# Sums of squares as two split passes, in a four-layer transformer kernel on one core

## The chip, the cores and the metric

The kernel runs on one core of one Trainium2 chip, as a single launch. The metric is device time in microseconds (us). The engines that matter here are TensorE (PE in the rows, with its weight loads as PEld), VectorE (DVE), ScalarE (ACT), GpSimd (POOL), and SyncE (SP), which only issues transfers.

## The reference, cut to what matters

The input is 512 tokens of 1024 features. A first block (a sparse indexed attention and a chunked attention side by side) is followed by four layers. Each layer is a norm, a token mixer, an output projection, a second norm and a gated feed-forward net of width 2752 (FFN); a last norm ends the program.

```python
def rmsnorm(x, g):
    xf = x.astype(jnp.float32)
    y = xf * lax.rsqrt(jnp.mean(xf * xf, axis=-1, keepdims=True) + EPS)
    return (y * g.astype(jnp.float32)).astype(x.dtype)

def diff_attention(...):               # layers 0 and 3, 8 heads of 128
    a = p[:, :, 0] - lam_full * p[:, :, 1]
    o = einsum(a, v)
    o = rmsnorm(o, subln) * (1.0 - lambda_init)
```

Layers 0 and 3 mix by difference attention, whose eight heads have a norm of their own; layer 1 by stick-breaking attention; layer 2 by a sliding window.

## The kernel before, in words

Features lie on the 128 partitions and tokens along the free axis, so that a norm needs a sum over partitions. Eight tiles `h[:, k, :]` of 128x512 hold the stream. ACT squares each tile and VectorE adds the squares into `var` (`add_square`, L1571). TensorE then multiplies `var` by a 128x128 matrix of ones (`square_sum`, L525), so that every partition holds the sum, in the PSUM bank `out`. This product is in full float32.

From `out` the chain to the scale `r` is: VectorE `var` (L1613), ACT logarithm and exponential (L1136, L1138), three VectorE steps (L1616 to L1620). TensorE doesn't wait for `r`: it projects the unnormed tiles, and VectorE multiplies by `r` when it takes a result out of PSUM.

Every large product is split: a float32 value is cut into a high part of reduced precision (float32r) and a rest, and `three_passes` (L451) multiplies high by high, high by rest and rest by high, each pass one matmul of 512 columns. The weights come in pieces of 128x2048 through three buffers. SP loads a piece, ACT makes its high part (`split_hi`, L1104), POOL its rest in four instructions (L1055), and TensorE waits for the fourth (`wait_piece`). Each engine follows its own program order, and ACT's order matters here: in a norm it does the logarithm and exponential, and only then, in the stage behind it, the high part of that stage's third piece (number 2).

A piece has two halves (units) of eight groups, one group for each feature tile, and a group is three matmuls. `first_piece` runs seven groups of either half of piece 0, then the last group of half 0, then `square_sum`, then the last group of half 1.

In a mixer the projection is cut into quanta of one group (`Work.fill`), and these are laid between the attention's own steps. For the difference heads there is a loop of eight iterations t (`mix_diff`, L875 on TensorE), in each of which TensorE does the scores of head t (L849) with two quanta behind each of four score pairs, the product with the values of head t-1 (`pv`, L893), six quanta, the sum of squares of head t-1 (`squares`, L899), more quanta up to a number written out in `STARTS`, and the transposes of head t (`turn`, L854). VectorE's order in an iteration is: copy of the head's output to `od` (L1957), scaling of one softmax (L1971), one projection unit taken, the combination of both softmaxes into `e` (L1976), `ov` from the sum (L1983), the normed `od` (L1986), and the next `kt` or `v` taken (L1911, L1905). ACT squares `od` into `sq` (L1395), and takes the logarithm and exponential of `ov` (L1400, L1402).

After head 7, `early_out` runs the output projection on the finished heads; its last groups wait for head 7's low part `ol` (L1961).

In the first norm, `norm_in`, TensorE does 48 matmuls, the sum, four small matmuls for the bias table (L530), and then waits for piece 1. VectorE in that place waits for the constants and does three small steps before its norm.

Of the kernel before, what the change touches and what calls it, by code (L numbers as in the profile page):

```python
# [169 lines left out]
def plan_stages():  # L170
# [11 lines left out]
    def mix(mixer):  # L182
# [5 lines left out]
        if mixer == "diff":  # L188
            t.update(exped=64, rl_ready=8, c1_ready=8, e1_scaled=32, normed=32, o_taken=8, osq_ready=8, osum_done=8,
                     ov_ready=8, oln_ready=8, ors_ready=8, on_ready=8)  # L190
        elif mixer == "stick":
            t.update(absed=16, expabs=16, lned=16, above_ready=16, scanned=64, arg_ready=16)
        else:
            t.update(exped=64, sunk=16, lsum=16, rl_ready=16, normed=64)
        return t

    norm = {"sq_summed": 1, "var_ready": 1, "lnv_ready": 1, "rs_ready": 1, "newton": 2, "r_ready": 1}
    rtok = {"r_turned": 1, "rtok_ready": 1}
# [14 lines left out]
    for l in range(N_LAYERS):  # L213
# [7 lines left out]
                 (f"down{l}", residual(len(DOWN_K), l == N_LAYERS - 1))]  # L221
    plan += [("norm_last", dict(norm)), ("final", {"out_ready": KT})]
    stages, at = {}, {}
# [42 lines left out]
class Memory:  # L266
# [3 lines left out]
    def __init__(self, nc, ctx):  # L270
# [12 lines left out]
        self.ident = self.keep("ident", [P, P])  # L283
        self.ones = self.keep("ones", [P, P])
        self.r = self.keep("r", [P, S])
        self.var = self.keep("var", [P, S])
# [13 lines left out]
        self.sq = self.at("sq", [P, 2, S], sq_at)  # L300
        self.y = self.at("y", [P, S], sq_at)


# [151 lines left out]
def tensor_program(pe, m, st, plan):  # L455
# [13 lines left out]

    def first_piece(b, nb, signal):  # L470

# [12 lines left out]
        for half in range(2):  # L484
            feature_group(slot, half, KT - 1, X[KT - 1], out[half]).then_inc(m[signal], 1)
            if half == 0:
                square_sum(nb)
            yield

    def feature_piece(b, j, xs):  # L490

        wait_piece(b, j)
        slot = b.slot("piece", j, SLOTS)
        for half in range(2):
            wait_unit_free(b, 2 * j + half)
            out = m.ring[b.slot("unit_ready", 2 * j + half, 4)][:]
            for k in range(KT):
                ins = feature_group(slot, half, k, xs[k], out)
            ins.then_inc(m["unit_ready"], 1)

# [19 lines left out]
    X = [(m.xh[:, k, :], m.xl[:, k, :]) for k in range(KT)]  # L520

    def square_sum(nb):

        pe.wait_ge(m["sq_added"], nb.at("sq_added", 0))
        pe.matmul(m.out[:], m.ones[:], m.var[:], start=True, stop=True).then_inc(m["sq_summed"], 1)  # L525

# [257 lines left out]
    def project(b, mixer, nb):  # L784


        yield from first_piece(b, nb, "pu_ready")
        for p, kind in list(enumerate(PIECES_OF[mixer]))[1:]:
# [4 lines left out]
            for half in range(2):  # L793
# [10 lines left out]
                else:  # L804
                    for k in range(KT):
                        ins = feature_group(slot, half, k, X[k], out)
                        if k < KT - 1:
                            yield
# [66 lines left out]
    def mix_diff(b, nb, ob):  # L875
# [21 lines left out]
        def squares(h):  # L897
            pe.wait_ge(m["osq_ready"], b.at("osq_ready", h + 1))
            pe.matmul(m.out[:], m.ones[:], m.sq[:, h % 2, :], start=True, stop=True).then_inc(m["osum_done"], 1)  # L899
        for t in range(TILES):  # L900
# [5 lines left out]
            if t >= 1:  # L906
                pv(t - 1)
            work.fill(6)
            if t >= 1:
# [4 lines left out]
        pv(TILES - 1)  # L914
        work.fill(5)
        squares(TILES - 1)
# [79 lines left out]
    def up(b, nb):  # L996
        for _ in first_piece(b, nb, "unit_ready"):
            pass
        for j in range(1, LAST):
            feature_piece(b, j, X)  # L1000
        wait_piece(b, LAST)
# [94 lines left out]
def scalar_program(act, m, d, st, plan, n_pieces):  # L1096
# [270 lines left out]
    def mix_diff(b, layer):  # L1367
# [5 lines left out]
        for t in range(TILES + 2):  # L1373
# [16 lines left out]
            if 1 <= t < TILES + 1:  # L1390
                h = t - 1
                act.wait_ge(m["o_taken"], b.at("o_taken", h + 1))
                if h >= 2:
                    act.wait_ge(m["osum_done"], b.at("osum_done", h - 1))
                act.activation(m.sq[:, h % 2, :], m.od[h % 3][:], ACT.Square).then_inc(m["osq_ready"], 1)  # L1395
            hi_at(b, "diff", t, 2)
            if 1 <= t < TILES + 1:
# [144 lines left out]
def vector_program(dve, m, st, plan):  # L1542
# [12 lines left out]
    def chain(ins):  # L1555
        own.done(ins)
        own.settle()
# [21 lines left out]
    def first(b):  # L1579
        dve.memset(m.ones[:], 1.0).then_inc(m["set_up"], 1)  # L1580
        for k in range(KT):
# [28 lines left out]

    def norm(b):
        dve.wait_ge(m["sq_summed"], b.at("sq_summed", 1))
        dve.tensor_scalar(m.var[:], m.out[:], 1.0 / D, EPS, ALU.mult, ALU.add).then_inc(m["var_ready"], 1)  # L1613
# [315 lines left out]
    def mix_diff(b, layer):  # L1929
        slot = MIXER[:layer].count("diff")  # L1930
        scale = 1.0 - lambda_init(layer)

        def block(t, j, i):
            return m.e[t % 2][j][:, BLOCK_OFF[i]:BLOCK_OFF[i] + CAUSAL_W[i]]
        take_qk_v(b, 0, -0.125)
        take_qk_v(b, 1, -0.125)
        for t in range(TILES + 2):
# [25 lines left out]
            if t < TILES:  # L1963
# [6 lines left out]
                for i in range(TT):  # L1970
                    dve.tensor_scalar(block(t, 1, i), block(t, 1, i), m.c1[:, i:i + 1], None,  # L1971
                                      ALU.mult).then_inc(m["e1_scaled"], 1)
                take_qk_v(b, 3 * t + 3, -0.125)
                for i in range(TT):
                    dve.wait_ge(m["e1_scaled"], b.at("e1_scaled", TT * t + i + 1))
                    dve.scalar_tensor_tensor(block(t, 0, i), block(t, 0, i), m.rl[:, t % 2, 0, i:i + 1],  # L1976
                                             block(t, 1, i), ALU.mult, ALU.add).then_inc(m["normed"], 1)
            if 1 <= t < TILES + 1:
                h = t - 1
# [412 lines left out]
```

## Time and profile before

| what | value |
|---|---|
| median of 3 runs | 2755.92 us (2753.28 to 2756.44) |
| the profiled execution | 2751.82 us, its span 2750.0 us |
| TensorE busy | 2671.9 us, 97% |
| VectorE, ACT, POOL busy | 1477.1, 1130.8, 1154.8 us |
| granted TensorE clock, mean | 0.99 |

The profile is of one execution. Matmuls overlap in it, since each is recorded from its start to its modelled end, so that the step from one start to the next says what a matmul costs TensorE. A timeline row can hold several instructions (x4), with the time from the first start to the last end.

### The profile page before, as it was taken

The numbers are of one execution on the slowest core, as the hardware profiler recorded it, in microseconds if no ns is written. First come the engines' busy times: TensorE is split into PE (matmuls) and PEld (weight loads), VectorE is DVE, ScalarE is ACT, GpSimd is POOL, SyncE is SP. The second block draws the span as 40 slices with busy tenths as digits, with TensorE's granted clock in tenths as the row PEclk, the third lists the DMA queues.
The fourth block names the chain that finished last, engine by engine and source line by source line (L and its number), as shares of the span: only waits on it lengthen the run. The fifth ranks groups of instructions, "written<-read, shape, count | busy, mean of one in ns | idle before, by whom it ended". The sixth has DMA issues, their size and how long they took to land.

```text
span 2750.0 us, 32627 instructions
## 1 busy us (share of the span) xinstructions
PE 2671.9 (97%) x13156; PEld 2146.8 (78%) x13156; DVE 1477.1 (54%) x2603; ACT 1130.8 (41%) x1553; POOL 1154.8 (42%) x864
## 2 busy tenths in 40 slices
PE   8898899999999999999999999999999999999997
PEld 7796577777888887777888876788888777788886
DVE  5688646657655136557555235575531565575522
ACT  4543834444333235564333235443332344443321
POOL 3353043325445542225445542354455433454452
PEclk9899999999999999999999999999999999999999
DMA  4125022213223221112222331222223322222232
GB/s 161 62 93 184 1 92 85 85 57 104 101 92 107 107 96 62 62 62 92 92 101 99 117 114 47 77 92 103 96 108 107 108 85 69 84 100 92 94 121 77
DMA packets 45607, 253.48 MB, mean 92 GB/s; under 512 B 4560, under 2 KB 9184, under 8 KB 17936
## 3 DMA queue, kind: packets, MB, share of 16 engines
q1 hardware_dynamic: 34656, 232.18, 24.0%
q10 hardware_dynamic: 10800, 19.20, 2.2%
q8 instruction: 104, 1.70, 0.3%
q14 instruction: 47, 0.39, 0.0%
HBM read 249.21 MB, written 10.55 MB: 94 GB/s over the span
## 4 chain that ended last, share of the span: by engine, by line
PE 84%; DVE 7%; ACT 4%; POOL 2%; DMA 2%; issue 1%; ACTq 0%; DVEq 0%; SPq 0%
PE ring L451 71%; PE ring L849 3%; POOL wlo L1055 2%; PE turn L854 2%; PE out L893 1%; PE turn L451 1%; DMA raw<-in_pieces 1%; PE ring L604 1%; ACT whi L1104 1%; DVE mask L1823 1%; PE ring L686 1%; DVE w L1820 1%; PE out L937 1%; DVE sp L2008 1%; ACT e L1311 1%
## 5 line engine op out<-in xcount | busy, mean ns | idle before, releaser
L1055 POOL TENSOR_TENSOR wlo<-raw,whi 128x512 fp32r<-128x512 f32 x860 | 1154.6, 1374 | 1561.3 <-ACT whi L1104 1561.3
L451 PE MATMUL ring<-xh,whi 128*128 128x512 f32 x1888 | 754.4, 400 | 12.8 <-DVE xl L1561 8.6
L451 PE MATMUL ring<-xh,wlo 128*128 128x512 f32 x1888 | 737.3, 391 | 0.0
L451 PE MATMUL ring<-xl,whi 128*128 128x512 f32 x1888 | 737.2, 390 | 0.0
L1104 ACT ACTIVATE whi<-raw 128x2048 fp32r<-128x2048 f32 x215 | 411.4, 1914 | 430.3 <-DMA raw<-in_pieces 415.4
L451 PEld LDWEIGHTS ring<-xh,whi 128*128 128x128 f32 x1888 | 355.7, 188 | 118.7 <-issue 44.6
L451 PEld LDWEIGHTS ring<-xh,wlo 128*128 128x128 f32 x1888 | 355.4, 188 | 75.3
L451 PEld LDWEIGHTS ring<-xl,whi 128*128 128x128 f32 x1888 | 355.9, 188 | 72.7 <-issue 3.4
L2115 DVE SCALAR_TENSOR_TENSOR taps<-u,conv,taps 128x511 f32<-128x511 f32 (+1 forms) x344 | 300.6, 920 | 16.2 <-ACT taps L1504 13.7
L2129 DVE TENSOR_TENSOR u<-ring,r 128x512 f32<-128x512 f32 x168 | 114.4, 687 | 298.0 <-PE ring L451 298.0
L2105 DVE TENSOR_TENSOR h<-ring,h 128x512 f32<-128x512 f32 x72 | 49.6, 689 | 413.5 <-PE ring L775 375.0
L1504 ACT ACTIVATE taps<-u,conv 128x512 f32<-128x512 f32 x172 | 137.9, 809 | 300.7 <-DVE u L2129 299.6
L451 PE MATMUL ring<-hh,whi 128*128 128x512 f32 x672 | 261.4, 389 | 0.0
L451 PE MATMUL ring<-hl,whi 128*128 128x512 f32 x672 | 261.4, 389 | 0.0
L451 PE MATMUL ring<-hh,wlo 128*128 128x512 f32 x672 | 261.4, 389 | 0.0
L451 PE MATMUL ring<-whi,xh 128*128 128x256 f32 x672 | 198.1, 295 | 0.7 <-POOL wlo L1055 0.7
L451 PE MATMUL ring<-wlo,xh 128*128 128x256 f32 x672 | 189.9, 283 | 0.0
L451 PE MATMUL ring<-whi,xl 128*128 128x256 f32 x672 | 189.9, 283 | 0.0
L451 PEld LDWEIGHTS ring<-hl,whi 128*128 128x128 f32 x672 | 126.1, 188 | 26.2
L451 PEld LDWEIGHTS ring<-hh,wlo 128*128 128x128 f32 x672 | 126.1, 188 | 26.2
L451 PEld LDWEIGHTS ring<-hh,whi 128*128 128x128 f32 x672 | 126.2, 188 | 26.2
L451 PEld LDWEIGHTS ring<-whi,xh 128*128 128x128 f32 x672 | 128.4, 191 | 16.8 <-issue 13.9
(281 smaller groups left out, 3395.9 us busy)
## 6 DMA issues: line engine op xcount, KB each, us to landing
raw<-in_pieces SPq DMA_DIRECT2D x215, 1024.0 KB, 4.8
toep<-diag_store ACTq DMA_DIRECT2D x16, 512.0 KB, 3.6
diag_store<-diag_row ACTq DMA_DIRECT2D x1, 5120.0 KB, 24.6
band_store<-band_row ACTq DMA_DIRECT2D x1, 3072.0 KB, 34.0
h<-in_x SPq DMA_DIRECT2D x4, 512.0 KB, 6.8
wbias<-band_store ACTq DMA_DIRECT2D x4, 512.0 KB, 7.6
result<-h SPq DMA_DIRECT2D x8, 256.0 KB, 2.1
raw<-in_pieces SPq DMA_DIRECT2D x4, 256.0 KB, 6.9
```

What stands on the lines that cost most here:

```text
L451: ins = pe.matmul(out, stationary, moving, start=first and n == 0, stop=last and n == 2)
L604: ins = pe.matmul(out, x[:, tok], weights[slot][:, w], start=i == 0 and weights is m.whi and x is passes[0][0], stop=i == len(tiles) - 1 a ...
L686: pe.matmul(bank(("score", p, j, i))[:, 0:n], q[:, i * P:(i + 1) * P], k[:, 0:n], start=True, stop=True).then_inc(m["unit_ready"], 1)
L849: pe.matmul(m.ring[2 + j][:, 0:n], qs[part, i * P:(i + 1) * P], ks[part, lo:lo + n], start=True, stop=True).then_inc(m["su_ready"], 1)
L854: ins = pe.transpose(m.turn[:, to:to + P], src[:, at:at + P], m.ident[:])
L893: ins = pe.matmul(m.out[:, kk * P:S], m.v[h // 2 % 2][:, kk, P * (h % 2):P * (h % 2) + P], m.aT[h % 2][:, at:at + S - kk * P], start=kk == ...
L1055: ins = pool.tensor_tensor(m.wlo[slot][:, part], m.raw[slot][:, part], m.whi[slot][:, part].bitcast(F32), ALU.subtract)
L1104: act.activation(m.whi[p % SLOTS][:], m.raw[p % SLOTS][:], ACT.Copy).then_inc(m["hi_done"], 1)
L1504: act.activation(taps[g][:], m.u[g][:], ACT.Identity, scale=cols[:, 4 * g + 2:4 * g + 3], bias=cols[:, 4 * g + 3:4 * g + 4]).then_inc(m["t ...
L2105: dve.tensor_tensor(m.h[:, k, :], ring(b, k)[:], m.h[:, k, :], ALU.add).then_inc(m["unit_taken"], 1)
L2115: dve.scalar_tensor_tensor(y[:, shift:S], m.u[g][:, 0:S - shift], cols[:, tap:tap + 1], y[:, shift:S], ALU.mult, ALU.add).then_inc(m[signa ...
L2129: dve.tensor_tensor(m.u[g][:], ring(b, 2 * t + g)[:], m.r[:], ALU.mult).then_inc(m["unit_taken"], 1)
```

## The change

The full-precision sum of squares becomes two matmuls of split operands. For nine norms (all but the last) VectorE rounds `var` to `var_h` and subtracts to get `var_l`, and TensorE multiplies both by a float32r matrix of ones and adds them in PSUM. The sum leaves `first_piece`; it now stands behind the second group of piece 1. For the 16 difference heads ACT squares `od` twice (exactly into `sq`, rounded into `osq_h`), and VectorE subtracts to get `osq_l`, behind the taken unit and ahead of the combination L1976. The sum of a head stands ten quanta behind `pv` in place of six, and seven in place of five for head 7.

```diff
     def first_piece(b, signal):
         for half in range(2):
             feature_group(slot, half, KT - 1, X[KT - 1], out[half]).then_inc(m[signal], 1)
-            if half == 0:
-                square_sum(nb)
             yield
...
+    SUM_AFTER = 2
+
+    def feature_piece(b, j, xs, nb=None):
...
             for k in range(KT):
                 ins = feature_group(slot, half, k, xs[k], out)
+                if nb and (half, k) == (0, SUM_AFTER - 1):
+                    square_sum(nb)
...
+    def sum_squares(high, low):
+        pe.matmul(m.out[:], m.ones_r[:], high, start=True, stop=False)
+        return pe.matmul(m.out[:], m.ones_r[:], low, start=False, stop=True)
+
     def square_sum(nb):
-        pe.wait_ge(m["sq_added"], nb.at("sq_added", 0))
-        pe.matmul(m.out[:], m.ones[:], m.var[:], start=True, stop=True).then_inc(m["sq_summed"], 1)
+        if not nb.totals["sq_split"]:
+            pe.wait_ge(m["sq_added"], nb.at("sq_added", 0))
+            pe.matmul(m.out[:], m.ones[:], m.var[:], start=True, stop=True).then_inc(m["sq_summed"], 1)
+            return
+        pe.wait_ge(m["sq_split"], nb.at("sq_split", 2))
+        sum_squares(m.var_h[:], m.var_l[:]).then_inc(m["sq_summed"], 1)
...
     def project(b, mixer, nb):
                     for k in range(KT):
                         ins = feature_group(slot, half, k, X[k], out)
+                        if (p, half, k) == (1, 0, SUM_AFTER - 1):
+                            square_sum(nb)
...
     def mix_diff(b, nb, ob):
         def squares(h):
-            pe.wait_ge(m["osq_ready"], b.at("osq_ready", h + 1))
-            pe.matmul(m.out[:], m.ones[:], m.sq[:, h % 2, :], start=True, stop=True).then_inc(m["osum_done"], 1)
+            pe.wait_ge(m["osqh_ready"], b.at("osqh_ready", h + 1))
+            pe.wait_ge(m["osql_ready"], b.at("osql_ready", h + 1))
+            sum_squares(m.osq_h[:], m.osq_l[:, h % 2, :]).then_inc(m["osum_done"], 1)
...
-            work.fill(6)
+            work.fill(10)
             if t >= 1:
                 squares(t - 1)
...
         pv(TILES - 1)
-        work.fill(5)
+        work.fill(7)
         squares(TILES - 1)
...
 # ACT, mix_diff
                 act.activation(m.sq[:, h % 2, :], m.od[h % 3][:], ACT.Square).then_inc(m["osq_ready"], 1)
+                if h >= 1:
+                    act.wait_ge(m["osum_done"], b.at("osum_done", h))
+                act.activation(m.osq_h[:], m.od[h % 3][:], ACT.Square).then_inc(m["osqh_ready"], 1)
...
 # VectorE
     def norm(b):
+        if b.totals["sq_split"]:
+            dve.wait_ge(m["sq_added"], b.at("sq_added", 0))
+            dve.tensor_copy(m.var_h[:], m.var[:]).then_inc(m["sq_split"], 1)
+            dve.wait_ge(m["sq_split"], b.at("sq_split", 1))
+            dve.tensor_tensor(m.var_l[:], m.var[:], m.var_h[:].bitcast(F32), ALU.subtract).then_inc(m["sq_split"], 1)
         dve.wait_ge(m["sq_summed"], b.at("sq_summed", 1))
...
     def mix_diff(b, layer):
+        def square_low(h):
+            dve.wait_ge(m["osq_ready"], b.at("osq_ready", h + 1))
+            dve.wait_ge(m["osqh_ready"], b.at("osqh_ready", h + 1))
+            dve.tensor_tensor(m.osq_l[:, h % 2, :], m.sq[:, h % 2, :], m.osq_h[:].bitcast(F32),
+                              ALU.subtract).then_inc(m["osql_ready"], 1)
...
                 take_qk_v(b, 3 * t + 3, -0.125)
+                if t >= 1:
+                    square_low(t - 1)
...
+            if t == TILES:
+                square_low(t - 1)
```

Beside this, `ones_r` is made once at the start, by a VectorE copy of `ones`, and memory is named for the new tiles in places that are free at that time.

## Rows read from the trace of the kernel before

**Rows 1.** The page's first part: busy us, share and instructions of each engine.
```profile
PE 2671.9 (97%) x13156; PEld 2146.8 (78%) x13156; DVE 1477.1 (54%) x2603; ACT 1130.8 (41%) x1553; POOL 1154.8 (42%) x864
```

**Rows 2.** Groups by form, PE: both sums; busy us, mean ns, idle before.
```profile
L899 PE MATMUL out<-sq,ones 128*128 128x512 f32 x32 | 16.4, 592 | 0.0
...
L525 PE MATMUL out<-var,ones 128*128 128x512 f32 x20 | 10.8, 618 | 2.2 <-DVE var L1571 2.2
```

**Rows 3.** Timeline of PE around a head's sum: start us, us, instruction.
```profile
446.24 1.02 PE L899 MATMUL out<-sq,ones 128*128 128x512 f32 x2
...
447.33 0.39 PE L451 MATMUL ring<-xl,whi 128*128 128x512 f32 x1
447.56 0.40 PE L451 MATMUL ring<-xh,wlo 128*128 128x512 f32 x1
```

**Rows 4.** Timelines of DVE, PE and ACT at layer 0's FFN norm; brackets hold idle time.
```profile
642.74 0.68 DVE L1571 TENSOR_TENSOR var<-var,sq 128x512 f32<-128x512 f32 x1
...
650.00 1.02 PE L525 MATMUL out<-var,ones 128*128 128x512 f32 x2
...
651.06 0.69 DVE L1613 TENSOR_SCALAR var<-out 128x512 f32<-128x512 f32 x1 [7.64 <-PE out L525]
...
654.39 1.92 ACT L1104 ACTIVATE whi<-raw 128x2048 fp32r<-128x2048 f32 x1
...
662.83 0.50 PE L451 MATMUL ring<-xh,whi 128*128 128x512 f32 x1 [0.22 <-POOL wlo L1055]
```

**Rows 5.** Timelines at the mixers' first scores: layer 0 (two rows), layer 2.
```profile
407.19 0.68 DVE L1911 SCALAR_TENSOR_TENSOR kt<-ring,r 128x512 f32<-128x512 f32 x1
...
408.39 0.49 PE L849 MATMUL ring<-kt,qt 64*128 64x128 f32 x4
...
1629.48 0.49 PE L849 MATMUL ring<-kd,qt 64*128 64x128 f32 x4 [0.54 <-DVE qt L1911]
```

**Rows 6.** Timelines of PE and DVE at the first norm.
```profile
22.87 1.24 PE L530 MATMUL turn<-onehot,relb 32*16 32x512 f32 x4 [0.23 <-DMA chunk<-in_chunk]
...
24.01 0.68 DVE L1613 TENSOR_SCALAR var<-out 128x512 f32<-128x512 f32 x1
...
24.82 0.39 PE L451 MATMUL ring<-whi,xh 128*128 128x256 f32 x1 [0.70 <-POOL wlo L1055]
```

**Rows 7.** Timelines of POOL, DVE and PE, layer 0's mixer, iteration 3.
```profile
493.53 5.58 POOL L1055 TENSOR_TENSOR wlo<-raw,whi 128x512 fp32r<-128x512 f32 x4 [9.45 <-ACT whi L1104]
...
493.77 5.89 DVE L1976 SCALAR_TENSOR_TENSOR e<-e,rl,e 128x128 f32<-128x128 f32 x4
...
502.30 0.68 DVE L1911 SCALAR_TENSOR_TENSOR kt<-ring,r 128x512 f32<-128x512 f32 x1
...
503.04 0.49 PE L849 MATMUL ring<-kt,qt 64*128 64x128 f32 x4 [0.52 <-DVE kt L1911]
```

**Rows 8.** The same in iteration 5, with ACT's square.
```profile
540.89 0.63 ACT L1395 ACTIVATE sq<-od 128x512 f32<-128x512 f32 x1 [2.96 <-DVE od L1957]
...
543.41 5.59 POOL L1055 TENSOR_TENSOR wlo<-raw,whi 128x512 fp32r<-128x512 f32 x4 [10.82 <-ACT whi L1104]
...
544.20 5.35 DVE L1976 SCALAR_TENSOR_TENSOR e<-e,rl,e 128x128 f32<-128x128 f32 x4
...
552.99 0.49 PE L849 MATMUL ring<-kt,qt 64*128 64x128 f32 x4
```

**Rows 9.** DVE and PE in iteration 6.
```profile
571.84 1.93 DVE L1976 SCALAR_TENSOR_TENSOR e<-e,rl,e 128x128 f32<-128x128 f32 x4
...
572.96 1.51 PE L854 MATMUL turn<-ident,e 128*128 128x128 f32 x10
```

**Rows 10.** PE and DVE at the end of layer 0's mixer.
```profile
608.54 1.02 PE L899 MATMUL out<-sq,ones 128*128 128x512 f32 x2
...
609.60 0.69 DVE L1983 TENSOR_SCALAR ov<-out 128x512 f32<-128x512 f32 x1 [3.01 <-PE out L899]
...
613.85 0.50 PE L451 MATMUL ring<-oh,whi 128*128 128x512 f32 x1 [0.86 <-DVE ol L1961]
```

More of the change, by code:

```diff
@@ L188, in mix @@
         if mixer == "diff":
-            t.update(exped=64, rl_ready=8, c1_ready=8, e1_scaled=32, normed=32, o_taken=8, osq_ready=8, osum_done=8,
+            t.update(exped=64, rl_ready=8, c1_ready=8, e1_scaled=32, normed=32, o_taken=8, osq_ready=8, osqh_ready=8, osql_ready=8, osum_done=8,
                      ov_ready=8, oln_ready=8, ors_ready=8, on_ready=8)
@@ L195, in mix @@
         return t
-    norm = {"sq_summed": 1, "var_ready": 1, "lnv_ready": 1, "rs_ready": 1, "newton": 2, "r_ready": 1}
+    norm = {"sq_split": 2, "sq_summed": 1, "var_ready": 1, "lnv_ready": 1, "rs_ready": 1, "newton": 2, "r_ready": 1}
     rtok = {"r_turned": 1, "rtok_ready": 1}
@@ L221, in plan_stages @@
                  (f"down{l}", residual(len(DOWN_K), l == N_LAYERS - 1))]
-    plan += [("norm_last", dict(norm)), ("final", {"out_ready": KT})]
+    plan += [("norm_last", {**norm, "sq_split": 0}), ("final", {"out_ready": KT})]
     stages, at = {}, {}
@@ L284, in __init__ @@
         self.ones = self.keep("ones", [P, P])
+        self.ones_r = self.keep("ones_r", [P, P], F32R)
         self.r = self.keep("r", [P, S])
@@ L301, in __init__ @@
         self.y = self.at("y", [P, S], sq_at)
+        self.var_h = self.at("var_h", [P, S], sq_at, F32R)
+        self.var_l = self.at("var_l", [P, S], sq_at + 2048, F32R)
+        self.osq_h = self.at("osq_h", [P, S], self.place["var"], F32R)
+        self.osq_l = self.at("osq_l", [P, 2, S], sq_at, F32R)
         consts = base + 49152
@@ L468, in feature_group, with first_piece @@
         return three_passes(pe, out, m.whi[slot][:, w], m.wlo[slot][:, w], *x, k == 0, k == KT - 1)
-    def first_piece(b, nb, signal):
+    def first_piece(b, signal):
         wait_piece(b, 0)
@@ L485, in first_piece @@
             feature_group(slot, half, KT - 1, X[KT - 1], out[half]).then_inc(m[signal], 1)
-            if half == 0:
-                square_sum(nb)
             yield
-    def feature_piece(b, j, xs):
+    SUM_AFTER = 2
+    def feature_piece(b, j, xs, nb=None):
         wait_piece(b, j)
@@ L784, in project @@
     def project(b, mixer, nb):
-        yield from first_piece(b, nb, "pu_ready")
+        yield from first_piece(b, "pu_ready")
         for p, kind in list(enumerate(PIECES_OF[mixer]))[1:]:
@@ L996, in up @@
     def up(b, nb):
-        for _ in first_piece(b, nb, "unit_ready"):
+        for _ in first_piece(b, "unit_ready"):
             pass
         for j in range(1, LAST):
-            feature_piece(b, j, X)
+            feature_piece(b, j, X, nb if j == 1 else None)
         wait_piece(b, LAST)
@@ L1579, in first @@
     def first(b):
-        dve.memset(m.ones[:], 1.0).then_inc(m["set_up"], 1)
+        chain(dve.memset(m.ones[:], 1.0))
+        dve.tensor_copy(m.ones_r[:], m.ones[:]).then_inc(m["set_up"], 1)
         for k in range(KT):
```

## The prediction, made before the changed kernel was run

> **What bounds the kernel now.** I read the page first: TensorE is busy for 97% of the span [rows 1], so a gain has to come out of TensorE's own work, and a loss can come from anything that makes it wait. Then the groups by form, for the sums themselves: 32 records belong to the 16 heads and 20 to ten norms [rows 2], two for each sum, and one of the ten norms (the last) stays as it is. Then the timelines of all engines around each place where the change works, since an average over the span says nothing here. The reader is to see in them how much room there is between the end of the chain that hangs on a sum and the TensorE instruction that needs it: mostly half a microsecond or none.
>
> **What the sums cost.** From the start of a head's sum to the start of the second matmul behind it are 1.09 us, and one step from matmul to matmul is 0.23 [rows 3]; so a full-precision sum takes 1.09 - 0.23 = 0.86 us. Two split passes are two ordinary matmuls of 512 columns, 0.46. The saving is 0.40 us for each of 9 + 16 = 25 sums, 10.0 us, if TensorE waits nowhere. Making `ones_r` at the start is hidden behind the transfers that TensorE waits for anyway.
>
> **The FFN norms.** Before, the sum starts at 650.00 and VectorE reads it at 651.06. The logarithm, the exponential and a table load follow on ACT, and only behind these, at 654.39, the high part of piece 2; POOL's rest follows, and TensorE stands idle for 0.22 us until it ends, at 662.83 [rows 4]. The same idle time, 0.21 or 0.22, stands at all four FFN stages. So the sum leads the chain that releases TensorE, by way of the weights. The change lets three groups pass ahead of the sum (the last of half 1, two of piece 1): 9 x 0.23 = 2.05 us later. The sum itself ends 0.40 earlier. VectorE's var therefore comes 1.65 us later, and so do the exponential, the high part, the rest and TensorE's piece 2. The 0.40 saved only lengthens the idle time. Four stages: +6.6 us. The two new VectorE steps cost nothing here: the last addition ends at 643.4 and VectorE is idle for 7.64 us [rows 4], while two steps like this addition take 1.4; without that cover they would be added whole. Since the operands would have been ready at the old place, the sum's new place is what costs.
>
> **The mixers' norms.** The first scores need `kt`, which is normed by `r`. In layer 0 it ends at 407.19 + 0.68 = 407.87 and the scores start at 408.39: 0.52 of room [rows 5], and layers 1 and 3 repeat this within 0.02. A chain that is 1.65 late costs 1.65 - 0.52 = 1.15 net in each, the 0.40 again lost in the wait. In layer 2 TensorE already waits 0.54 for `qt` [rows 5]: +1.65. In sum 3 x 1.15 + 1.65 = +5.1 us. The bias transfers that ACT issues behind the exponential are as late as the rest. Behind the scores everything follows TensorE, and I see no idle time that would give this back.
>
> **The first norm.** TensorE's order is sum, bias table, piece 1. VectorE reaches its norm at 24.01, behind the constants [rows 6]; before, the sum needed only the squares and was over by then. Now both VectorE steps begin at 24.01 and the sum waits for them. Each costs no more than the 0.68 of rows 4, so the sum starts at about 25.4, ends at 25.85, and the bias table (1.24) ends at 27.1, against a start of piece 1 at 24.82 [rows 6]. I take +2.2; the copy may be shorter (+1.9) or wait for POOL (+2.8).
>
> **The heads.** The subtraction stands on VectorE ahead of the combination L1976, so everything behind it there is later by one step, 0.68 at most [rows 4] (I count 0.6, an estimate, as neighbours overlap a little), and ACT's second square (0.63 at most [rows 8]) makes the high part behind it, and so POOL's work, later as well. TensorE's transposes, `ov`, `od` and the next `kt` are queued behind these. Iteration by iteration, the net on TensorE:
> - 1, 4 and 7: there is room, and the saving stays: 3 x -0.40.
> - 2 and 6: in 6 the transposes last 1.51, since they catch up with a combination that ends at 573.77 [rows 9]. They end 0.6 later, +0.6. In 2 the combination ends just ahead of the transposes: the saving goes, 0.
> - 3: the combination takes 5.89 beside POOL, `kt` comes late and the scores wait 0.52 [rows 7]. The subtraction gets in ahead of POOL, whose first instruction then begins with the subtraction's end at 494.4, not 493.53: +0.87. The gap of 0.52 means that nothing is saved.
> - 5: `kt` is just in time for scores at 552.99 [rows 8]. POOL's start moves from 543.41 to 543.95 at least, and the subtraction would start at 544.20, beside POOL. Alone the combination takes 1.93 [rows 9], beside POOL's four instructions 5.89 [rows 7]: about 1.0 for each POOL instruction that is met. One more is met here: the combination ends near 550.9 in place of 549.55, +1.35, less 0.1 of room: +1.25.
> - 8, behind the last head: the sum stands two quanta later, 2 x 3 x 0.23 = 1.37, and ends 0.40 earlier. `ov` is read at 609.60, just behind the sum, and TensorE already waits 0.86 for `ol` of that head [rows 10]: +0.97.
>
> That is -1.20 + 0.60 + 0.87 + 1.25 + 0.97 = +2.5 a mixer; layer 3 has the same idle times, so +5.0 for both. The four more quanta ahead of a head's sum don't matter otherwise, since VectorE comes to `ov` only behind its combination. Below, if the subtraction never meets POOL, 3 and 5 cost 0.6 and 0.5: +1.5 a mixer. Above, if it or what follows meets one POOL instruction more in two further iterations: +4.7. If the whole is hidden but for iteration 8, a mixer gains 7 x 0.40 - 0.97 = 1.8.
>
> The trace shows that the combination slows beside POOL [rows 7, 9]. The Trainium skill, SBUF — State Buffer, section "Who interferes with whom", states that a VectorE instruction with two SBUF inputs contends with a GpSimd instruction that reads SBUF, and that the one which issues second blocks until the other ends. By that rule, which speaks against the change, the subtraction is such an instruction and the sum is as above; without it, 2.0 us less. The trace agrees, 5.89 against 1.93.
>
> **The sum.** +6.6 + 5.1 + 2.2 + 5.0 = +18.9 us. The profiled execution took 2751.8 (span 2750.0), so it becomes 2770.7. The median shown is 4.1 above that execution; it becomes 2755.9 + 18.9 = 2774.8. The 10 us that the passes save are inside this sum: all but those of iterations 1, 4 and 7 end in waits.
>
> **The rivals.**
> - The chain behind `r` has room, and TensorE's saving counts. For it: TensorE is 97% busy and the passes are truly shorter. Against: 0.22 idle at each FFN stage, 0.52 or no room in the mixers. It decides where the weights' conversion or `kt` could come 1.65 us later without a wait; then every place saves 0.40, and the time is 2755.9 - 10 = 2746. I give faster 0.05.
> - The norms' lateness is hidden but the heads' extra VectorE work isn't: 8 norms x -0.40 = -3.2, with the first norm's 2.2 and the heads' 5.0: +4, 2760. With the smaller costs of the heads it is +1, 2757. Chance 0.06, most of it within 0.2%.
> - The norms cost as above, and the heads' extra work is hidden: 13.9 - 2 x 1.8 = +10.3, 2766. For it: VectorE is busy for only 54% [rows 1]. Against: iterations 3, 5, 6 and the end are already tight. Chance 0.10.
> - The subtraction makes a new chain with POOL in most iterations: 4.7 a mixer and the upper price of the first norm, +24, 2780, or beyond. Chance 0.09.
> - That the passes aren't shorter is hardly open: the same kind of matmul stands in the rows next to the sum.
>
> **Numbers.** The forecast has 0.70. Predicted 2774.8 us. Its own bounds: first norm 1.9 to 2.8, heads 3.0 to 9.4, norms within 1 us; below, the range takes in the third rival, above, most of the fourth: 2765 to 2781, with about 0.83 inside. What a measurement can tell here is about 0.2%, 5.5 us. Slower by more than that: 0.70 + 0.10 + 0.09 = 0.89; within it 0.06; faster 0.05.
>
> **What would show it right or wrong.** In the profile after: the two passes of a sum advance the next start by 0.46 where 0.86 stood. In each FFN stage the idle time ahead of piece 2, put down to POOL's wlo, is about 0.22 + 1.65 + 0.40 = 2.3 us; the first scores of layers 0, 1 and 3 wait about 1.5 us for `kt`, and those of layer 2 about 2.6 for `qt`. At the start the bias table comes at 25.9 or so. In the difference mixers the waits for `kt` in iterations 3 and 5 are longer, near 1.8 and 1.6, and the last wait for `ol` is 2.2. TensorE's busy time falls while its idle time grows by more. The prediction is wrong if these waits don't grow: if ACT converts piece 2 without waiting for the exponential, or if VectorE has regained its step before TensorE needs its result.

## The result and the profile after

The changed kernel takes 2782.75 us, the median of 5 runs (2781.96 to 2783.83), against 2755.25 for the kernel before beside it (2753.28 to 2756.44): ratio 1.0103, interval 1.0089 to 1.0116. That is 27.5 us slower. The direction was forecast, with 18.9 us, and the time lies 1.75 us above the range. The profiled execution took 2782.95 us, its span 2781.1, at a mean granted clock of 0.986.

The page's first part, after:

```profile
PE 2672.3 (96%) x13156; PEld 2150.6 (77%) x13156; DVE 1492.3 (54%) x2638; ACT 1141.6 (41%) x1569; POOL 1154.9 (42%) x864
```

The busy time of PE hardly moves against [rows 1], though 25 sums became shorter, so the sign "TensorE's busy time falls" did not show. The granted clock is enough to hide it: its mean fell from 0.990 to 0.986, which over these spans loses about 9.5 us more (an estimate from the unrounded means, 0.9895 and 0.9862), nearly the 10 that the sums save. In e1 below, where all 25 sums are split too, the mean is 0.988 and TensorE is busy for 2667.5 us. TensorE's idle time (span less busy time) grew from 78.1 to 108.8 us. The groups by form show the new sums, and the waits of PE (what it waited for, us in all, times, longest) show what came with them:

```profile
L536 PE MATMUL out<-osq_h,ones_r 128*128 128x512 f32 x16 | 6.7, 421 | 6.6 <-DVE osq_l L1969 6.6
...
L536 PE MATMUL out<-var_h,ones_r 128*128 128x512 f32 x9 | 4.0, 448 | 4.8 <-DVE var_l L1644 4.8
```

```profile
PE ring L458 <- POOL wlo L1079: 13.8, 10, 2.2
PE ring L872 <- DVE kt L1944: 9.6, 7, 1.5
PE out L536 <- DVE osq_l L1969: 6.6, 6, 1.1
...
PE ring L458 <- DVE ol L2000: 4.4, 2, 2.2
PE ring L872 <- DVE qt L1944: 2.6, 1, 2.6
```

In the kernel before the same view had 8.0 us for `wlo`, 1.0 for `kt`, 1.7 for `ol`, 0.5 for `qt`, and nothing for the two waits that now stand ahead of the sums themselves (for `osq_l` here, and 4.8 for `var_l` in the groups above). The growth of the first four was forecast, and so was a wait for `var_l` at the first norm. The third line, six waits for the subtraction of the heads, was not.

The timelines of VectorE and TensorE at layer 0's FFN norm and at the first scores of layers 0 and 2:

```profile
657.10 0.43 DVE L1642 CAST var_h<-var 128x512 fp32r<-128x512 f32 x1
657.56 0.69 DVE L1644 TENSOR_TENSOR var_l<-var,var_h 128x512 fp32r<-128x512 f32 x1
666.36 0.69 DVE L1646 TENSOR_SCALAR var<-out 128x512 f32<-128x512 f32 x1 [8.11 <-PE out L537]
```

```profile
417.31 0.49 PE L872 MATMUL ring<-kt,qt 64*128 64x128 f32 x4 [1.49 <-DVE kt L1944]
...
665.68 0.40 PE L536 MATMUL out<-var_h,ones_r 128*128 128x512 f32 x1
665.92 0.40 PE L537 MATMUL out<-var_l,ones_r 128*128 128x512 f32 x1
...
678.09 0.50 PE L458 MATMUL ring<-xh,whi 128*128 128x512 f32 x1 [2.20 <-POOL wlo L1079]
...
1649.60 0.60 PE L872 MATMUL ring<-kd,qt 64*128 64x128 f32 x4 [2.58 <-DVE qt L1944]
```

The operands of the sum are ready at 658.25, the sum starts at 665.68 and is read 0.68 later; where 0.22 us stood ahead of piece 2 [rows 4] there are 2.20. At the scores, 1.49 stands where there was room, and 2.58 where 0.54 stood [rows 5].

### The profile page after: what moved, and what is told of

Its sections match the earlier page's. It is cut to its first block, busy times and chain, and to the rows that moved or that the text cites. A ratio compares the mean times of both kernels' runs of the same rounds, so it can differ in the third digit from the quotient of the medians.

```text
span 2781.1 us, 32710 instructions
## 1 busy us (share of the span) xinstructions
PE 2672.3 (96%) x13156; PEld 2150.6 (77%) x13156; DVE 1492.3 (54%) x2638; ACT 1141.6 (41%) x1569; POOL 1154.9 (42%) x864
## 4 chain that ended last, share of the span: by engine, by line
PE 81%; DVE 10%; ACT 4%; POOL 2%; issue 2%; DMA 1%; SPq 0%; DVEq 0%; ACTq 0%
PE ring L458 69%; PE ring L872 3%; POOL wlo L1079 2%; PE turn L877 2%; PE out L916 1%; DMA raw<-in_pieces 1%; PE turn L458 1%; PE ring L625 1%; DVE e L2017 1%; DVE mask L1856 1%; PE ring L707 1%; ACT whi L1128 1%; DVE w L1853 1%; PE out L961 1%; DVE e L2010 1%
## 5 line engine op out<-in xcount | busy, mean ns | idle before, releaser
L2158 DVE SCALAR_TENSOR_TENSOR taps<-u,conv,taps 128x511 f32<-128x511 f32 (+1 forms) x344 | 293.4, 898 | 16.7 <-ACT taps L1531 13.5
```

The lines of the kernel that those rows point to most:

```text
L2158: dve.scalar_tensor_tensor(y[:, shift:S], m.u[g][:, 0:S - shift], cols[:, tap:tap + 1], y[:, shift:S], ALU.mult, ALU.add).then_inc(m[signa ...
```

## The experiments

All ratios are to the kernel before, run on the same chip between the others; the changed kernel was run once more beside e7, e10 and e12 (e11). A ratio here isn't the quotient of the two medians and differs from it by up to 0.0008. The last column is the difference of the medians.

| run | median us (range) | ratio, interval | us over before |
|---|---|---|---|
| changed kernel | 2782.75 (2781.96 to 2783.83) | 1.0103, 1.0089 to 1.0116 | +27.5 |
| changed, beside (e11) | 2781.11 (2780.0 to 2784.8) | 1.0112, 1.0098 to 1.0126 | +28.9 |
| norms' sum at the old place (e1) | 2762.86 (2760.49 to 2764.23) | 1.0038, 1.0023 to 1.0053 | +9.8 |
| heads in full precision (e2) | 2773.73 (2768.82 to 2777.73) | 1.0077, 1.006 to 1.0095 | +20.6 |
| first norm in full precision (e3) | 2776.0 (2775.66 to 2777.3) | 1.0087, 1.0072 to 1.0102 | +22.9 |
| extra matmuls in the first norm (e4) | 2784.01 (2779.74 to 2788.22) | 1.0115, 1.0097 to 1.0132 | +30.9 |
| the same, beside e11 (e12) | 2784.48 (2784.14 to 2788.59) | 1.0125, 1.0112 to 1.0139 | +32.3 |
| later sum in even iterations (e5) | 2775.48 (2773.05 to 2778.38) | 1.0085, 1.007 to 1.01 | +23.0 |
| heads without subtraction (e6) | 2771.72 (2770.58 to 2772.54) | 1.0069, 1.0056 to 1.0083 | +19.2 |
| first norm's split ahead (e7) | 2778.78 (2776.09 to 2782.72) | 1.0102, 1.0089 to 1.0116 | +26.6 |
| all early, heads in full (e8) | 2748.39 (2746.7 to 2752.85) | 0.9987, 0.9978 to 0.9996 | -4.1 |
| sum still earlier (e9) | 2745.45 (2742.29 to 2747.8) | 0.9975, 0.9965 to 0.9985 | -7.1 |
| e9 with split heads (e10) | 2750.12 (2748.41 to 2753.67) | 0.9993, 0.9984 to 1.0002 | -2.1 |

### Each part undone by itself

**The norms' place (e1).** The split stays, the sum goes back behind the last group of half 0:

```diff
-    def first_piece(b, signal):
+    def first_piece(b, nb, signal):
...
         for half in range(2):
             feature_group(slot, half, KT - 1, X[KT - 1], out[half]).then_inc(m[signal], 1)
+            if half == 0:
+                square_sum(nb)
             yield
...
-                if nb and (half, k) == (0, SUM_AFTER - 1):
-                    square_sum(nb)
...
-                        if (p, half, k) == (1, 0, SUM_AFTER - 1):
-                            square_sum(nb)
```

> The changed kernel with the split sum of the eight norms of the layers put back to its old place (behind the last group of half 0); heads and first norm as changed. Theory (the place makes the chain behind the sum late): from a stage-by-stage comparison of the two traces these eight norms cost 4 x 1.6 + 3 x 1.2 + 1.65 = 11.7 us; at the old place the sum is 0.40 shorter and the whole chain earlier by that, so 8 x -0.40 = -3.2. Difference -14.9: about 2768 us. Idle time ahead of piece 2 in the FFN stages back to about 0.2. Rival (VectorE's two new steps and the split itself cost, wherever the sum stands): about 2783, as changed.

17.7 us of the 27.5 go, 2.8 more than expected. In the traces, layer 2's mixer gives back 3.20 where 2.05 was counted, and layer 1's FFN stage 3.64 where 2.0 was; the granted clock has a part in both (see the dips below). The waits of PE for `wlo` and `qt` are no longer than in the kernel before (8.0 and 0.5 there):

```profile
PE ring L458 <- POOL wlo L1077: 5.8, 10, 1.1
PE ring L870 <- DVE kt L1942: 5.1, 4, 1.3
...
PE ring L870 <- DVE qt L1942: 0.5, 1, 0.5
```

Of the waits for `kt` only the heads' four stay. The split with its two VectorE steps is not what costs in these norms; the three groups that pass ahead of the sum are. From one norm's sum to the next, an FFN stage took 353.20 us before, 354.82 in the changed kernel (356.45 in layer 1) and 352.80 here: +1.62, and -0.40 with the place undone, both as forecast.

**The heads (e2).** Squares, sum and fills as in the kernel before.

> The changed kernel with the sixteen heads' sums back in one full-precision pass at their old places, norms as changed. Theory: the two mixers are 4.65 us longer each by the stage-by-stage comparison, so -9.3: about 2773.5 us. Rival (VectorE has room at 54% busy, the heads cost at most what was predicted, 5.0): 2778 or more.

6.9 us by the medians, with runs that spread over 9. Closer is a stretch of the trace: from the first product with the values of layer 0 to the first projection group of `ol` (in the kernel before 439.89 to 613.85, which is [rows 10]'s last row) it takes

```
kernel before                 173.96 us
changed kernel                178.61 us
e2, heads in full precision   174.00 us
e5, later in even iterations  175.78 us
e6, no subtraction            172.41 us
```

So the heads' part costs 4.65 us in this mixer. Layer 3's takes 178.61 in the changed kernel too, so both cost 9.3, and undoing it gives all of that back.

**The first norm (e3).** `("norm_in", {**norm, "sq_split": 0})`: this one norm in full precision.

> The changed kernel with the first norm alone back in one full-precision pass, which waits for the squares and not for VectorE's order behind the constants. Theory (the wait of 4.75 us costs twice: as a wait of about 2.2 net, and by a lower granted clock behind it, 3.3): -5.5, about 2777.2 us, and the granted clock stays at 1.00 in the first 41 us. Rival (only the wait): -2.2, 2780.5.

4.6 us less, nearer the 5.5 that the trace shows than the 2.2 of the forecast.

### What in the heads costs

The timelines of PE, VectorE and POOL around the sum of iteration 2 in the changed kernel:

```profile
472.24 2.32 PE L916 MATMUL out<-aT,v 128*128 128x512 f32 x8
...
482.71 0.47 PE L536 MATMUL out<-osq_h,ones_r 128*128 128x512 f32 x1 [1.01 <-DVE osq_l L1969]
```

```profile
478.05 3.32 DVE L2010 TENSOR_SCALAR e<-e,c 128x128 f32<-128x128 f32 x4
481.28 0.68 DVE L1944 SCALAR_TENSOR_TENSOR kt<-ring,r 128x512 f32<-128x512 f32 x1
481.88 0.68 DVE L1969 TENSOR_TENSOR osq_l<-sq,osq_h 128x512 fp32r<-128x512 f32 x1
482.48 1.93 DVE L2017 SCALAR_TENSOR_TENSOR e<-e,rl,e 128x128 f32<-128x128 f32 x4
```

```profile
474.98 5.50 POOL L1079 TENSOR_TENSOR wlo<-raw,whi 128x512 fp32r<-128x512 f32 x4 [13.83 <-ACT whi L1128]
```

POOL works on its rest from 474.98 to 480.48. VectorE's scaling of one softmax runs beside it and takes 3.32; in iteration 5, where POOL starts later, the same four instructions took 1.28. The subtraction stands behind scaling and `kt` and so ends at 482.56, while the sum's place comes at 481.70: TensorE stands for 1.01 us. Iterations 4 and 6 wait 1.14 each, and there too the scaling takes 3.32 beside POOL. If the wait is only that the sum comes too early for the subtraction, two more quanta of cover ought to take it away:

```diff
-            work.fill(10)
+            work.fill(12 if t % 2 == 0 else 10)
```

> In the heads, behind the output product, twelve quanta of fill work instead of ten ahead of the sum in the even iterations (2, 4, 6); ten stay in the odd ones. If the even iterations' sum, ten quanta (7.0 us) behind, comes ahead of VectorE's subtraction (7.9 to 8.4 us behind) and TensorE stands 1.01, 1.14 and 1.14 us for it, then twelve quanta (8.4 us) take away those six waits: iteration 2 costs nothing, iteration 4 -0.40, iteration 6 +0.6, that is -2.35 us a mixer, -4.7 over both: 2778.0 us. Rival: a fixed delay of the subtraction shows up wherever the sum stands, as ov and with it the scores' kt come later by the same 1.4 us: unchanged, 2782 to 2784 us.

2775.48, and the six waits are gone. The sum of iteration 2 now follows without one:

```profile
481.19 0.39 PE L536 MATMUL out<-osq_h,ones_r 128*128 128x512 f32 x1
481.42 0.39 PE L537 MATMUL out<-osq_l,ones_r 128*128 128x512 f32 x1
```

The stretch falls by 2.83 us, and the time over the kernel before from 27.5 to 23.0 (expected: 4.7 less). Next, no subtraction at all:

```diff
-                act.activation(m.sq[:, h % 2, :], m.od[h % 3][:], ACT.Square).then_inc(m["osq_ready"], 1)
-                if h >= 1:
-                    act.wait_ge(m["osum_done"], b.at("osum_done", h))
-                act.activation(m.osq_h[:], m.od[h % 3][:], ACT.Square).then_inc(m["osqh_ready"], 1)
+                act.activation(m.osq_l[:, h % 2, :], m.od[h % 3][:], ACT.Square).then_inc(m["osq_ready"], 1)
...
-            sum_squares(m.osq_h[:], m.osq_l[:, h % 2, :]).then_inc(m["osum_done"], 1)
+            pe.matmul(m.out[:], m.ones_r[:], m.osq_l[:, h % 2, :], start=True, stop=True).then_inc(m["osum_done"], 1)
...
-                if t >= 1:
-                    square_low(t - 1)
...
-            if t == TILES:
-                square_low(t - 1)
```

> Leaves out the rests of the heads' squares: ScalarE writes each square once, as float32r, VectorE subtracts nothing, TensorE adds up one pass at the same place, ten and seven quanta behind the output product. If the heads pay for the subtraction (its place on VectorE's queue and beside POOL) then all of the heads' +4.65 us a mixer goes, and each of the 16 sums is one pass of 0.23 us where two full-precision ones took 0.86: about -7 us a mixer, 2768.5 us. Rival: the heads pay for the later place of the sum (ten quanta against six) and not for the subtraction: the later place stays, -1 to -2 us a mixer from the pass saved alone, 2779 to 2781 us.

Neither figure: 2771.7 lies between the two. The rows say why:

```profile
510.10 0.49 PE L872 MATMUL ring<-kt,qt 64*128 64x128 f32 x4 [1.20 <-DVE kt L1940]
...
559.36 0.49 PE L872 MATMUL ring<-kt,qt 64*128 64x128 f32 x4 [0.52 <-DVE kt L1940]
...
620.28 0.50 PE L458 MATMUL ring<-oh,whi 128*128 128x512 f32 x1 [2.25 <-DVE ol L1996]
```

Against the changed kernel,

```profile
513.23 0.49 PE L872 MATMUL ring<-kt,qt 64*128 64x128 f32 x4 [1.29 <-DVE kt L1944]
...
565.28 0.49 PE L872 MATMUL ring<-kt,qt 64*128 64x128 f32 x4 [1.27 <-DVE kt L1944]
...
627.43 0.51 PE L458 MATMUL ring<-oh,whi 128*128 128x512 f32 x1 [2.20 <-DVE ol L2000]
```

the wait of iteration 5 falls from 1.27 to 0.52: that was the subtraction, which met POOL there. Those of iteration 3 and of the end stay; at the end it is the later place of the sum, two quanta as forecast. The stretch is 6.2 us shorter, near the 7 of the first theory; 8 x 0.23 = 1.8 of it at most is the pass that went. The other 4.4 go with the subtraction and with ACT's second square, which this run leaves out as well and doesn't part from it.

### The first norm and the granted clock

The timeline of PE at the first norm, and the windows behind it (busy time of PE, PEld, DVE, ACT and POOL, then the granted clock), in the changed kernel:

```profile
25.77 0.80 PE L536 MATMUL out<-var_h,ones_r 128*128 128x512 f32 x1 [4.75 <-DVE var_l L1644]
26.36 0.63 PE L537 MATMUL out<-var_l,ones_r 128*128 128x512 f32 x1
26.93 2.31 PE L551 MATMUL turn<-onehot,relb 32*16 32x512 f32 x4
```

```profile
21.00:27.00 6.00, 1.25 (x4) 0.58 (x4) 3.13 (x5) 0.21 (x1) 3.71 (x3) 0.84 0.58 205
27.00:30.00 3.00, 3.00 (x8) 1.17 (x9) 1.57 (x3) 2.21 (x3) 0.00 (x0) 0.50 0.00 0
30.00:34.00 4.00, 4.00 (x28) 4.00 (x28) 3.16 (x6) 1.92 (x3) 3.07 (x3) 0.76 0.01 4
34.00:41.00 7.00, 7.00 (x61) 7.00 (x61) 6.21 (x18) 2.65 (x3) 4.01 (x4) 1.00 0.04 9
```

The sum comes 0.4 us behind the forecast 25.4. But TensorE stood for 4.75 us ahead of it, and behind that the granted clock is 0.50, the lower of its two levels (1.2 of 2.4 GHz), for 3 us and 0.76 for 4 more; before, it was 1.00 through all of this. The bias table takes 2.31 where 1.24 stood [rows 6]. At 41 us the kernel is 5.55 us late, by an estimate 2.2 by the wait and 3.3 by the clock. To part these two, sixteen matmuls that nobody reads were put in the idle time, with the wait unchanged:

```diff
+        for _ in range(16):
+            pe.matmul(m.out[:], m.ones_r[:], m.xh[:, 0, :], start=True, stop=True)
```

> The changed kernel with 16 matmuls of 512 columns put on TensorE ahead of the first norm's sum; they multiply what lies there and their result is overwritten, so they only fill the wait for VectorE (some 3.7 of 4.75 us). Theory (the idle time lowers the granted clock): the wait for the split stays, sum at about 25.8, but the clock stays at 1.00 and the matmuls behind it are full speed: -3.3, about 2779.5 us. Rival (the clock is low there for another cause, or the loss is the wait alone): 2782.8, no change.

> The kernel with sixteen extra matmuls in the first norm's idle time, once more, beside the changed kernel on one chip, as its first total (2784.0, runs from 2779.7 to 2788.2) did not show the 2.9 us that its rows gain by 36 us of the span. If the gain stands and the rest is granted-clock dips that vary from run to run, its median is 2 to 4 us under the changed kernel beside it. Rival: more work early is paid back by a lower granted clock in the attention stage behind it: within 1 us of the changed kernel or above it.

> The changed kernel itself, as a measure for the others of this call: 2780 to 2783 us if the loss is the same 27.5 us on this chip; both theories expect this.

The windows of e12:

```profile
21.00:27.00 6.00, 5.49 (x23) 3.75 (x22) 3.53 (x6) 0.21 (x1) 3.97 (x3) 1.00 0.59 209
27.00:30.00 3.00, 3.00 (x21) 2.31 (x20) 1.61 (x3) 2.44 (x3) 0.00 (x0) 1.00 0.02 5
30.00:34.00 4.00, 4.00 (x36) 4.00 (x35) 3.14 (x7) 1.69 (x3) 3.29 (x3) 1.00 0.00 0
```

The clock stays at 1.00 with the subtraction as late as in the changed kernel (the sum starts at 26.04), so what lowers it is TensorE's idleness. Piece 1 starts at 27.87, and at 27.50 in e4, against 29.16 in the changed kernel and 24.82 before [rows 6]. The total isn't lower, though, in either run, and beside e11 it is 3.4 us higher. My expectation failed there; how far the cause was found stands under the dips of the clock below. The other way is to take the wait away: the two VectorE steps ahead of the wait for the constants.

```diff
 # VectorE, first(b), ahead of the wait for the constants
+        split_sum(st["norm_in"])
...
-    def norm(b):
+    def split_sum(b):
         if b.totals["sq_split"]:
...
+    def norm(b):
+        if b is not st["norm_in"]:
+            split_sum(b)
```

> The first norm's cast and subtraction stand ahead of VectorE's wait for the constants, all else as in the changed kernel. If the first norm costs 5.5 us because the two steps start late behind that wait and TensorE's clock falls to 0.50 to 0.76 behind the 4.75 us without work, then the sum starts at 22.7 us and no longer at 25.8, the clock stays at 1.00 through the first 41 us, and the time is 5.6 us under the changed kernel beside it (some 2777). Rival: only the wait goes and the clock falls anyway: 2 to 3 us under it.

The sum starts at 22.68 and the norm of layer 0 5.6 us earlier than in e11 (405.16 against 410.77). The clock still falls a little (0.83 and 0.78 in the first two of these windows, behind 1.78 us of idle time). The medians show 2.3 us, within intervals that overlap; the total doesn't settle this one, the rows do.

### Dips of the clock behind the norms' waits

The start of one norm's sum to the start of the next, us, from the traces:

```
                  FFN 0    FFN 1    FFN 2    layer 2's mixer
kernel before    353.20   353.19   353.20   171.17
changed          354.82   356.45   354.82   174.06
changed (e11)    354.82   356.43   356.38   174.09
e2               356.29   356.43   354.82   175.21
e3               354.81   356.46   356.36   174.11
e5               354.82   354.83   354.86   173.67
e6               354.84   356.43   354.81   173.99
e4               356.44   356.42   354.86   174.29
e12              356.44   356.41   354.83   174.01
e7               356.43   356.44   354.82   174.17
e1               352.81   352.80   352.81   170.86
e8               352.80   352.80   352.81   170.88
e9               352.32   352.32   352.32   168.52
e10              352.32   352.99   352.32   170.30
```

Where the FFN stage waits 2.20 us, it comes in two lengths, 354.8 and some 1.6 more, and nothing between. The windows of the changed kernel around the wait of layer 1, where it took the longer form:

```profile
1294.15 0.50 PE L458 MATMUL ring<-xh,whi 128*128 128x512 f32 x1 [2.22 <-POOL wlo L1079]
```

```profile
1290.00:1296.00 6.00, 3.78 (x15) 2.74 (x14) 5.90 (x6) 2.44 (x2) 4.58 (x4) 0.90 0.47 169
1296.00:1300.00 4.00, 4.00 (x15) 3.17 (x14) 3.86 (x4) 0.64 (x1) 4.00 (x4) 0.72 0.02 8
1300.00:1304.00 4.00, 4.00 (x19) 3.34 (x18) 3.61 (x5) 1.82 (x4) 1.16 (x1) 1.00 0.02 4
```

6 x 0.10 + 4 x 0.28 = 1.7 us lost at the lower clock. In e5, whose stage took the short form, the same wait has 1.00 behind it:

```profile
1286.00:1300.00 14.00, 11.79 (x52) 9.46 (x51) 13.37 (x14) 5.34 (x6) 9.30 (x7) 1.00 0.21 76
```

Over the nine traces with the late sum (the changed kernel twice, e2 to e7, e12), 14 of the 27 stages FFN 0 to 2 have the long form; of 15 in the five without it (before, e1, e8, e9, e10), none. So the late sum costs its 1.62 and, in about half of the cases, 1.6 more. This also is where e4 and e12 lost what they had gained: both have the long form in layer 0, and the changed kernel has not. Their mixer of layer 0 is 1.0 and 1.6 us longer too than that of e11, and a dip stands there as well, behind the last wait for `ol`: from 626 to 632 us the clock is 0.72 in both, and 1.00 in e11 behind the same 2.20 us of wait. Over the ten traces with split heads or the heads' later sum, the clock dips behind 11 of the 20 such waits; over the four with the heads as before, where the wait is 0.86, behind none of 8. What decides which wait is followed by a dip stays open; that extra work early is paid back by the clock later is neither shown nor excluded.

### A version without the losses

**All early (e8).** The norms' sum as in e1, the first norm as in e7, the heads as in the kernel before.

> The layers' norms in two split passes at the place where the full-precision pass stood (behind the first half of the first piece), the heads in full precision as before, and the first norm's two VectorE steps ahead of its wait for the constants. If what costs is the later place, the heads' subtraction and the first norm's idle time, and the passes themselves are a gain of 0.40 us each, then all of the loss goes and nine times 0.40 are left: 3.6 us under the kernel before, about 2751.5 us. Rival: the split itself costs (VectorE's 1.1 us ahead of the sum, more than the pass saves) wherever the sum stands: the time is that of the kernel before or some us above it, 2755 to 2758 us.

4.1 us under the kernel before, near the expected 3.6. Each FFN stage is 0.40 shorter. The first norm doesn't gain: its sum waits 0.86 us, piece 1 starts 0.48 later than before, and the clock behind it is 1.00.

**One place earlier (e9).** In the changed kernel the operands of the eight norms are ready 4.5 to 7.5 us ahead of the sum (7.4 at layer 0's FFN norm), so 2.4 or more ahead of the old place, and it can come sooner: `if (half, k) == (1, 4): square_sum(nb)` in the first piece. That is three groups, 2.05 us, ahead of the old place, and not the 0.7 to 1.4 us of the expectation.

> As the run before, with the norms' sum one place earlier, five sixths of the way through the second half's groups counted from the end of the waiting (behind the fifth group of half 1 in the first piece, ahead of the last groups of both halves). If the chain from the sum to the next piece's operands has no room (idle 0.22 to 0.38 us at each FFN norm and 0.54 us at layer 2's scores in the kernel before), the sum coming 0.7 to 1.4 us earlier takes that idle time away: about 2 us under the run before, 2749.8 us. Rival: the split isn't ready there (VectorE's two steps of 1.1 us start when the last square is added), so TensorE waits for it ahead of the sum: 2752 to 2758 us.

2745.45, the fastest. The waits for `qt` and for the FFN's piece 2 are gone from its view of the waits (`wlo` seven times where the kernel before had eleven), and the FFN stages are 0.48 shorter than in e8.

```profile
PE ring L458 <- POOL wlo L1076: 6.9, 7, 2.0
...
PE ring L870 <- DVE kt L1943: 1.0, 2, 0.5
```

**With split heads (e10).** e9 and the heads of e5.

> The whole change with its places mended: the layers' norms as in the run with the earlier sum, the first norm's two VectorE steps ahead of the wait for the constants, and the heads split too, with twelve quanta ahead of the sum in the even iterations. If the heads' split costs +1.82 us a mixer even so (what the run with twelve quanta showed from the first output product to the first projection piece: 175.78 us against 173.96 before), then the time lies 3.6 us above the run with full-precision heads: about 2749 us, still under the kernel before. Rival: with the norms' waits gone the heads' saved passes (8 times 0.40 a mixer) come through: 2739 to 2745 us.

4.7 us over e9, with 175.76 us for the stretch of the heads (175.78 in e5). The heads' split costs even at its better place, and the whole change so mended is no more than level with the kernel before.

## Why the prediction fell short

- **The passes.** Right: 0.23 a pass, and -0.40 for each FFN stage where the sum isn't late (e1, e8).
- **The FFN norms, +6.6.** Right: +1.62 a stage, 2.20 idle where about 2.3 was forecast. Not in the sum: the clock dips behind that idle time, 1.6 us in about half of the stages.
- **The mixers' norms, +5.1.** Right in waits (1.49 and 2.58 against 1.5 and 2.6), +1.20 in layers 0, 1 and 3. Layer 2's mixer is 2.89 longer where 1.65 was forecast; the clock is enough for the 1.2 more (0.98 against 0.99 over 170 us there).
- **The first norm, +2.2.** The place was right, the size not: 5.55, twice the upper bound of 2.8. This is one step that failed: the prediction has no term for the granted clock, and so puts it at nothing without a reason. Behind the 4.75 us of idle time it was 0.50 and then 0.76, 3.3 us lost; with the idle time filled (e4, e12) it stayed at 1.00, as in the trace of before, where TensorE doesn't stand so long there.
- **The heads, +5.0.** This is the other step that failed: 9.3, just inside the heads' own bound of 9.4. From one product with the values to the next, iterations 1, 3, 5, 7 and the end came near the forecast (-0.39, +0.80, +1.10, -0.38 and +0.97; the waits of 3 and 5 are 1.29 and 1.27, less than "near 1.8 and 1.6"). Iteration 2 costs 0.87 and not 0, iteration 4 costs 0.97 and doesn't save 0.40. In 2 "the saving goes, 0" and in 4 "there is room" were wrong, as was the sentence that the four more quanta "don't matter otherwise". I asked who waits behind the subtraction on VectorE's queue, and not whether the sum would find the subtraction done: in 2, 4 and 6 TensorE comes to it 7.0 to 7.1 us behind the end of the product with the values, and the subtraction, queued behind a scaling that ran beside POOL, ends 8.0 behind it. Six waits, and 2.15 us more a mixer. That iteration 6 cost 0.72, near the forecast 0.60, was luck: without the wait, in e5, it saves 0.11.

The trace of the kernel before has what this reading needed, in iteration 2:

```profile
463.70 2.32 PE L893 MATMUL out<-aT,v 128*128 128x512 f32 x8
...
469.51 3.29 DVE L1971 TENSOR_SCALAR e<-e,c 128x128 f32<-128x128 f32 x4
```

The scaling ends 6.8 us behind the product, and a `kt` and the subtraction, at 0.6 each, make 8.0 where the sum was to come at 7.0.

The subtraction of iteration 5 starts beside POOL's work, as foreseen:

```profile
555.37 1.58 DVE L1969 TENSOR_TENSOR osq_l<-sq,osq_h 128x512 fp32r<-128x512 f32 x1
```

```profile
555.10 5.72 POOL L1079 TENSOR_TENSOR wlo<-raw,whi 128x512 fp32r<-128x512 f32 x4 [11.65 <-ACT whi L1128]
```

1.58 us, where 0.68 stood in iteration 2, behind POOL's end. The Trainium skill (SBUF — State Buffer, "Who interferes with whom") states that a VectorE instruction with two SBUF inputs contends with a GpSimd instruction that reads SBUF. The trace agrees, with these 1.58 against 0.68. The scaling, which has one tile as input, is slower beside POOL as well (3.32 against 1.28), and it was this that I didn't follow up.

With the measured terms the sum is 6.5 + 5.2 + 5.6 + 9.3 = 26.6; with layer 2's 1.2 and one dip of 1.6 it is 29.4, against medians of +27.5 and +28.9. The heads alone would have left the time inside the range: 18.9 + 4.3 = 23.2, that is 2779.1. By these terms it is the clock that carried it beyond 2781. The trace of the kernel before has stretches at a lower clock of its own (layer 1's mixer takes 261.3 us there and 256.7 in e8), so a closer account isn't to be had. Of the rivals, the fourth (the subtraction meets POOL in most iterations) came nearest in size, 4.7 a mixer against 4.65, but that is luck: it was the earlier scaling that met POOL. There is a slip in the second: with the heads at 1.5 a mixer it comes to -3.2 + 2.2 + 3.0 = +2.0, not +1.

## What to carry to other kernels

A reduction that is cheap for TensorE can stand at the head of a long chain; when its operands are prepared by an added step, first look whether they would be ready at the old place, and move the consumer only where they would not. Where the operands do come late, cost both sides of the new handover: who is queued behind the producer, and at what time the consumer arrives. And a wait that is put into a busy TensorE costs more than its length when the clock dips behind it, as it did here behind some waits of 1.8 to 4.75 us, so price such a stall from a trace that has one.

## What was not expected of the hardware

The granted clock reacts to a single wait in otherwise dense work. In these traces it stayed at 1.00 behind 0.86 us of idle time at the first norm, showed 0.83 and then 0.78 behind 1.78 us, and 0.50 and then 0.76 behind 4.75 us; behind the 2.2 us of the FFN stages it dipped in 14 cases of 27, each time for some 1.6 us of loss, and behind the 2.2 us at the end of the difference mixers in 11 of 20.
